# A decoder block on eight cores: gates and retention keys ahead of half of the query blocks, the third key ahead of the memory scores

## The chip, the cores and the metric

The kernel runs on the 8 cores of one Trainium2 chip. The cores do not speak to each other: each computes 64 of the 512 tokens of the output. The metric is the device time in microseconds of the slowest core. The profile is that of core 1, which had the longest span.

## The reference

A sequence of 512 tokens of width 1024, with 16 learned tokens ahead, goes through one block of a decoder in float32:

```python
a = rmsnorm(h, norm1_w);  proj = a @ w_in            # mq mk mv mo rq rk rv rg gates
h_m = mlstm_heads(mq, mk, mv, i_pre, f_pre)          # 4 heads, matrix memory with gates
ret = retention_heads(rotary(rq), rotary(rk), rv)    # 4 heads, fixed decay
y = concat[head_norm(sigmoid(mo) * h_m), silu(rg) * head_norm(ret)] @ w_out
h = h + y
q = rmsnorm(h, norm2_w) @ peer_w_query               # product keys: 8 heads x 16 of 16384 experts
h = h + sum_k softmax(top)_k * gelu(u_k . x) * v_k   # u, v: gathered rows of two tables
out = rmsnorm(h, final_norm_w)
```

Each head has 128 columns. The heads are computed here in their attention form: scores of the core's 64 tokens with all (at most 544) tokens, weighted by a matrix of decays.

## The kernel before

Every core holds up to 544 tokens (padding, the learned tokens, all tokens up to its own) in five tiles: one of 32 rows (tile 0), four of 128 (tiles 1 to 4; the core's own tokens are the last of tile 4). The tiles are treated in the order 4, 0, 1, 2, 3. The program is written out by hand for each engine, with a semaphore for each hand-over, so every engine works in the order of its text.

**Loads.** SyncE issues all weight loads. Blocks of 128x1024 floats (512 KB) of the input projection go through `raw`, a ring of 8 places: 8 query blocks (`B_Q`), key block 0 of the retention (`B_KR[0]`), 4 turned memory-key blocks (`B_KM`), key blocks 1 to 3, 8 output gate blocks (`B_O`), and later 8 blocks of the output projection. The ring's order is the order of issue; a block is issued when the one 8 places ahead has been used: for a key block that is when its low part is made (`k_lo`), for the others a count of used blocks (`w_used`). The value blocks (`wv`) take the place of the turned tokens and are issued when the fourth key is done (`k_done`).

**Tokens.** For each tile ScalarE computes 1/rms (`token_rstd`, L467 to L469), VectorE norms the rows (L670), TensorE turns them (`turn_rows`, L972, into banks 0 to 3), ScalarE copies a rounded high part (`high_xt`, L460) and VectorE subtracts it for the low part (`low_xt`, L662). The rows themselves are split in the same way (`high_rows`, L476 and L477, on ScalarE, and L694 on VectorE) for the weighted tokens later.

**TensorE up to the scores.** Query blocks are multiplied with the own tokens (`own_columns_times`, L958) between the tile turns; then come the gate matmuls (L999), the transposes of the query rows (L1020), retention key 0 (`retention_keys`, 48 matmuls in L937: high x high, high x low, low x high), the turned queries of the memory heads (L1031), the first half of key 1, sixteen transposes (L1043), the second half of key 1, memory scores 0 (L937), gate spread 0 (L1066, L1069), memory scores 1, spread 1, retention scores 0 (L1081), keys 2 and 3, and then the turned probabilities (L1090), the output gate blocks (L958), the weighted tokens (L1116, L937), the heads (L1131) and the output projection (L1168). Keys 0 and 2 are written to banks 0 and 1, keys 1 and 3 to banks 2 and 3.

**Key splits.** The high part of a key block is made on ScalarE (`split_high`, L484), the low part on GpSimd (`split_low`, L412). ScalarE's text places key 0 among the token rows, key 1 behind the query rows, key 2 behind the memory queries, and key 3 behind the two decays:

```python
act.wait_ge(u_done, 1)
...
decay(0)
decay(1)
...
split_high(3)
high_probs(pm_h, p_turned, p_hi)
```

`decay(j)` (L529) is an exponential over what spread j wrote (`u_done`). VectorE runs the gate rows (L705 to L723), the low parts of the memory queries (L730), the rotary turn of each key (`turn_keys`, L741 to L743, `k_turned`), the weights of memory and retention (L764, L769).

**Experts.** The top 16 experts of each head are found on VectorE; GpSimd then issues 64 gathers (L438) of 128 rows of 8 KB from HBM, VectorE takes the dot products (L900), ScalarE gelu and a diagonal (L616, L621), TensorE adds the weighted rows (L1237).

Of the kernel before, what the change touches and what calls it, by code (L numbers as in the profile page):

```python
# [23 lines left out]
ALU = mybir.AluOpType  # L24
# [36 lines left out]
U_BANK = [0, 2]  # L61
# [52 lines left out]

def ring_use(b):

    if b < B_V:
        return b
    if B_WO <= b < B_PQ:
        return b - NH  # L120
    return None


RINGED = [b for b in range(B_END) if ring_use(b) is not None]


def mixer_peer_kernel(nc, x_keys, x_own_in, w_blocks, w_gates, gate_bias, head_gain_in, gain1_in, gain2_in, final_gain,
                      keys_in, consts_in, gate_consts, rope_in, ret_in, w_experts, out):
    ctx = ExitStack()
    with ctx:  # L130
# [119 lines left out]
        w_used, k_hi, k_lo, k_done, k_turned = (sem(n) for n in ("w_used", "k_hi", "k_lo", "k_done", "k_turned"))  # L250
# [86 lines left out]
        @block.sync  # L337
        def _(sp):
            def load_block(b):
                n = ring_use(b)  # L340
                if n >= RING:
                    before = RINGED[n - RING]
                    if before in B_KR:
                        sp.wait_ge(k_lo, B_KR.index(before) + 1)
                    else:
                        sp.wait_ge(w_used, blocks_used(before))
                sp.dma_start(raw[:, n % RING, :], w_blocks[b, :, :]).then_inc(w_loaded[n % RING], 16)  # L347

            def load_tokens(t):
                sp.dma_start(xf[0:ROWS[t], t, :], x_keys[tile_cols(t), :]).then_inc(x_loaded[t], 16)  # L350

            sp.dma_start(gain_row[:, :], gain1_in).then_inc(first_loaded, 16)
            load_tokens(KT - 1)
            load_tokens(0)
            load_tokens(1)
            load_block(B_Q)
            load_block(B_Q + 1)
            load_tokens(2)
            load_block(B_Q + 2)
            load_tokens(3)  # L360
            load_block(B_Q + 3)
            load_block(B_Q + 4)
            sp.dma_start(wg[:, :, :], w_gates).then_inc(wg_loaded, 16)
            sp.dma_start(gb[:, :], gate_bias).then_inc(wg_loaded, 16)
            for b in range(B_Q + 5, B_Q + KD):
                load_block(b)
            load_block(B_KR[0])
            sp.dma_start(consts[:, :], consts_in).then_inc(const_loaded, 16)
            sp.dma_start(gconst[:, :], gate_consts).then_inc(const_loaded, 16)
            for b in range(B_KM, B_KR_LAST):  # L370
                load_block(b)
            sp.dma_start(rope[:, :, :], rope_in).then_inc(rope_loaded, 16)
            for b in range(B_KR_LAST, B_O + 1):
# [34 lines left out]
        def _(pool):  # L408
# [13 lines left out]
            split_low(0)  # L422
# [21 lines left out]
        def _(act):  # L444
# [59 lines left out]
            for n in range(3):  # L504
                high_rows(n)
            act.wait_ge(w_used, KD)
            nc.scalar.copy(q_rows, ps[:, 4, :]).then_inc(q_rows_ready, 1)
            split_high(0)
            high_rows(3)
            high_rows(4)  # L510
            act.wait_ge(q_tr, 1)
            nc.scalar.copy(qT[:, :, :].rearrange("p g (h q) -> p h g q", q=NQ), ps[:, 5, :].rearrange("p (h g q) -> p h g q", g=2, q=NQ)).then_inc(q_ready, 1)
            split_high(1)

            act.wait_ge(g_an, 1)
            link(nc.scalar.activation(g_rows[:, 2, :], g_rows[:, 2, :], ACT.Exp))
            nc.scalar.activation(g_rows[:, 2, :], g_rows[:, 2, :], ACT.Ln, bias=1.0).then_inc(g_ln, 1)
            for b in range(4):
# [4 lines left out]
            split_high(2)  # L523
# [8 lines left out]
            link(nc.scalar.copy(own_col[:, 0:2], ps[:, 1, OWN_AT:OWN_AT + 2]))  # L532
            nc.scalar.activation(own_col[:, 2:4], ps[:, 1, OWN_AT + 2:OWN_AT + 4], ACT.Exp, scale=-1.0).then_inc(floor_ready, 1)
# [110 lines left out]
        def _(dve):  # L644
# [45 lines left out]
            for n, t in enumerate(NORM_OF):  # L690
                r = ROWS[t]
                dve.wait_ge(xn_hi, n + 1)
                low_rows = xn_h[THIRD_ROWS, t, :] if t == 0 else xn_l[:, t, :]
                nc.vector.tensor_tensor(low_rows, xf[0:r, t, :], xn_h[0:r, t, :].bitcast(F32), ALU.subtract).then_inc(xn_split, 1)  # L694


# [16 lines left out]
            link(nc.vector.memset(one, 1.0))  # L713

# [30 lines left out]
            for b in range(4):  # L745
                low_qp(b)

            dve.wait_ge(rope_loaded, 16)
            turn_keys(0)
            dve.wait_ge(q_ready, 1)  # L750
            for src, dst in ((high, low), (low, high)):
                nc.vector.tensor_tensor(per_head(tmp[dst, 0, :]), per_head(qT[src, 1, :]),
                                        rope[src, 1, OWN].unsqueeze(1).broadcast_to([P // 2, RH, NQ]), ALU.mult)
            link(nc.vector.tensor_tensor(per_head(qrot[:, :]), per_head(qT[:, 1, :]), rope[:, 0, OWN].unsqueeze(1).broadcast_to([P, RH, NQ]), ALU.mult))
            nc.vector.tensor_tensor(qrot[:, :], qrot[:, :], tmp[:, 0, :], ALU.add).then_inc(rot_ready, 1)
# [177 lines left out]
        def _(pe):  # L933
# [52 lines left out]
            own_columns_times(B_Q, 4, range(0, 2))  # L986
            turn_rows(2)
            own_columns_times(B_Q, 4, range(2, 3))
            turn_rows(3)
            own_columns_times(B_Q, 4, range(3, 5))  # L990
            turn_rows(4)
            own_columns_times(B_Q, 4, range(5, KD))
# [11 lines left out]
            def retention_keys(h, cs=range(2)):  # L1004
                pe.wait_ge(k_lo, h + 1)
                if h >= 2:
                    pe.wait_ge(k_turned, h - 1)
                    pe.wait_ge(d_exp, h - 1)
# [8 lines left out]

            pe.wait_ge(q_rows_ready, 1)
# [3 lines left out]
            retention_keys(0)  # L1022
# [12 lines left out]
            retention_keys(1, range(0, 1))  # L1035
# [10 lines left out]
            retention_keys(1, range(1, 2))  # L1046
# [10 lines left out]
            def spread_gates(j):  # L1057

                pe.wait_ge(k_turned, j + 1)
                if j == 0:  # L1060
                    pe.wait_ge(g_u, 1)
                    for odd in range(2):
                        part = slice(odd * NQ, (odd + 1) * NQ)
                        for n in range(2):
                            at = OWN_AT + 2 * n
                            nc.tensor.matmul(ps[part, 1, at:at + 2], own_rows[:, n, :], ident[0:MH, odd:MH:2], start=True, stop=True)  # L1066
# [33 lines left out]
            retention_keys(2)  # L1100
# [235 lines left out]
```

## Time and profile before

| | us |
|---|---|
| median of 3 runs | 357.1 (356.92 to 360.94) |
| profiled execution | 356.7 |
| its span on core 1, the slowest | 354.7 (cores 352.2 to 354.7) |
| TensorE matmuls busy | 257.7 (73%) |
| VectorE busy | 181.1 (51%) |
| ScalarE busy | 103.2 (29%) |
| GpSimd busy | 78.0 (22%) |
| DMA, mean over the span | 287 GB/s, 101.95 MB |

The span runs from the first to the last instruction of a core; the profiled execution's own time has 2.0 us more around it. All times in the rows further down are microseconds from the start of the span. A busy share is an average over stages with different limits, so the chain of waits and the order of time of each engine say more than the table.

### The profile page before, as it was taken

The numbers are of one execution on the slowest core, as the hardware profiler recorded it, in microseconds if no ns is written. First come the engines' busy times: TensorE is split into PE (matmuls) and PEld (weight loads), VectorE is DVE, ScalarE is ACT, GpSimd is POOL, SyncE is SP. The second block draws the span as 40 slices with busy tenths as digits, with TensorE's granted clock in tenths as the row PEclk, the third lists the DMA queues.
The fourth block names the chain that finished last, engine by engine and source line by source line (L and its number), as shares of the span: only waits on it lengthen the run. The fifth ranks groups of instructions, "written<-read, shape, count | busy, mean of one in ns | idle before, by whom it ended". The sixth has DMA issues, their size and how long they took to land.

```text
span 354.7 us, 3606 instructions; the slowest of 8 cores (352.2 to 354.7 us)
## 1 busy us (share of the span) xinstructions
PE 257.7 (73%) x1316; PEld 127.3 (36%) x1316; DVE 181.1 (51%) x412; ACT 103.2 (29%) x258; POOL 78.0 (22%) x76
## 2 busy tenths in 40 slices
PE   4979999999999989697555645466627566666663
PEld 1537699894999825352101001011001010010100
DVE  0768896135612023899444489344499343344340
ACT  4666531102222123117222224222143222222123
POOL 1002220200000001713634322433214533331000
PEclk9999999999999999799756555855556755555555
DMA  6999984017999993799999999999999999999971
GB/s 185 310 327 333 311 215 156 3 61 218 300 334 345 330 323 139 237 309 333 344 344 346 337 347 339 340 341 319 332 341 345 343 340 347 337 336 346 317 255 30
DMA packets 19468, 101.95 MB, mean 287 GB/s; under 512 B 2261, under 2 KB 2517, under 8 KB 11258
## 3 DMA queue, kind: packets, MB, share of 16 engines
q0 software_dynamic: 9216, 67.11, 55.7%
q1 hardware_dynamic: 10154, 34.47, 30.2%
q8 instruction: 10, 0.16, 0.2%
q10 hardware_dynamic: 80, 0.13, 0.1%
q14 instruction: 8, 0.07, 0.0%
HBM read 101.45 MB, written 0.26 MB: 287 GB/s over the span
## 4 chain that ended last, share of the span: by engine, by line
DMA 48%; PE 32%; DVE 8%; ACT 4%; issue 2%; POOL 2%; SPq 1%; DVEq 0%; POOLq 0%
DMA rows<-in_w_experts,eidx 44%; PE ps L937 15%; PE ps L1237 5%; DMA raw<-in_w_blocks 4%; DVE rows L900 3%; PE ps L958 2%; PE ps L1131 2%; PE ps L1168 2%; POOL rows L438 2%; ACT xn_h L477 1%; PE ps L1196 1%; PE ps L1031 1%; ACT diag L621 1%; SPq L347 1%; PE ps L1116 1%
## 5 line engine op out<-in xcount | busy, mean ns | idle before, releaser
L1237 PE MATMUL ps<-rows,diag 128*64 128x512 f32 x256 | 110.4, 970 | 75.6 <-ACT diag L621 75.1
L900 DVE SCALAR_TENSOR_TENSOR rows<-rows,hg 128x1024 f32<-128x1024 f32 x64 | 77.7, 1226 | 86.7 <-DMA rows<-in_w_experts,eidx 86.7
L438 POOL DMA_INDIRECT rows<-in_w_experts,eidx x64 | 67.3, 1052 | 184.4 <-PE ps L1237 107.7
L1237 PEld LDWEIGHTS ps<-rows,diag 128*64 128x64 f32 x256 | 18.4, 191 | 166.8 <-ACT diag L621 164.1
L616 ACT ACTIVATE acts<-dots,rstd 128x1 f32<-128x1 f32 x64 | 18.9, 295 | 124.1 <-DVE rows L900 124.1
L621 ACT ACTIVATE diag<-gmask,acts 128x64 f32<-128x64 f32 x64 | 22.3, 349 | 2.1
L412 POOL TENSOR_TENSOR wk_l<-raw,wk_h 128x1024 fp32r<-128x1024 f32 x4 | 9.5, 2382 | 59.0 <-ACT wk_h L484 59.0
L937 PE MATMUL ps<-xt_h,wk_h 128*128 128x272 f32 x64 | 18.8, 294 | 0.9 <-POOL wk_l L412 0.9
L958 PE MATMUL ps<-raw,xq 128*64 128x512 f32 x64 | 17.2, 663 | 2.2 <-DMA raw<-in_w_blocks 2.1
L937 PE MATMUL ps<-xt_h,wk_l 128*128 128x272 f32 x64 | 18.5, 289 | 0.0
L937 PE MATMUL ps<-xt_l,wk_h 128*128 128x272 f32 x64 | 18.4, 288 | 0.0
L937 PEld LDWEIGHTS ps<-xt_h,wk_h 128*128 128x128 f32 x64 | 12.0, 188 | 2.3 <-issue 1.2
L937 PEld LDWEIGHTS ps<-xt_l,wk_h 128*128 128x128 f32 x64 | 12.1, 188 | 0.0
L937 PEld LDWEIGHTS ps<-xt_h,wk_l 128*128 128x128 f32 x64 | 12.0, 188 | 0.0
L670 DVE SCALAR_TENSOR_TENSOR xf<-xf,rstd,ps 128x1024 f32<-128x1024 f32 (+2 forms) x6 | 6.5, 1098 | 8.9 <-ACT rstd L469 8.8
L546 ACT COPY paT<-ps 128x512 f32<-128x512 f32 x8 | 4.7, 587 | 18.4 <-PE ps L937 18.4
L937 PE MATMUL ps<-xt_h,qp_h 128*128 128x272 f32 x32 | 9.3, 291 | 0.0
L1196 PE MATMUL ps<-wv,xt 128*64 128x256 f32 x64 | 9.3, 456 | 0.0
L937 PE MATMUL ps<-xt_h,qp_l 128*128 128x272 f32 x32 | 9.3, 290 | 0.0
L937 PE MATMUL ps<-xt_l,qp_h 128*128 128x272 f32 x32 | 9.2, 288 | 0.0
L937 PE MATMUL ps<-pm_h,xn_h 128*128 128x256 f32 x32 | 9.1, 283 | 0.0
L937 PE MATMUL ps<-pr_h,xn_h 128*128 128x256 f32 x32 | 9.1, 283 | 0.0
(215 smaller groups left out, 387.7 us busy)
## 6 DMA issues: line engine op xcount, KB each, us to landing
raw<-in_w_blocks SPq DMA_DIRECT2D x32, 512.0 KB, 14.3
wv<-in_w_blocks SPq DMA_DIRECT2D x16, 512.0 KB, 11.1
pq<-in_w_blocks SPq DMA_DIRECT2D x8, 512.0 KB, 11.2
xf<-in_x_keys SPq DMA_DIRECT2D x4, 512.0 KB, 8.3
rows<-in_w_experts,eidx POOLq DMA_INDIRECT x64, 23.2
rope<-in_rope SPq DMA_DIRECT2D x1, 544.0 KB, 14.0
ret<-in_ret SPq DMA_DIRECT2D x1, 544.0 KB, 10.1
wg<-in_w_gates SPq DMA_DIRECT2D x1, 256.0 KB, 13.8
```

The lines of the kernel that those rows point to most:

```text
L412: nc.gpsimd.tensor_tensor(wk_l[:, h % 2, :], raw[:, ring_use(B_KR[h]) % RING, :], wk_h[:, h % 2, :].bitcast(F32), ALU.subtract).then_inc(k ...
L438: nc.gpsimd.indirect_dma_start(out=rows[:, n % GRING, :, :].rearrange("p a d -> p (a d)"), out_offset=None, in_=w_experts, in_offset=bass. ...
L616: link(nc.scalar.activation(acts[:, i, k:k + 1], dots[:, i, k:k + 1], ACT.Gelu, scale=norm2))
L621: nc.scalar.mul(diag[:, n % DRING, :], gmask[:, i % 2, k, :], acts[:, i, k:k + 1]).then_inc(diag_ready, 1)
L670: nc.vector.scalar_tensor_tensor(xf[0:r, t, cols], xf[0:r, t, cols], rstd[0:r, t:t + 1], gain1[0:r, cols], ALU.mult, ALU.mult).then_inc(do ...
L900: nc.vector.scalar_tensor_tensor(rows[:, n % GRING, 0, :], rows[:, n % GRING, 0, :], 1.0, hg[:, :], ALU.mult, ALU.mult, accum_out=dots[:, ...
L937: ins = nc.tensor.matmul(out_ap, s_, m_, start=first and i == 0, stop=last and i == 2)
L958: ins = nc.tensor.matmul(column_tile(bank, half), xq[:, k, :], w[:, half * 512:(half + 1) * 512], start=k == 0, stop=k == KD - 1)
L1131: ins = nc.tensor.matmul(column_tile(V_BANK[g], odd)[:, pair(j)], paT[:, g, k, h * NQ:(h + 1) * NQ], w[h][:, k * P:(k + 1) * P], start=k = ...
L1168: ins = nc.tensor.matmul(column_tile(0, half), y[:, h, :], w[:, half * 512:(half + 1) * 512], start=False, stop=h == NH - 1)
L1196: ins = nc.tensor.matmul(column_tile(4 + i % 2, second)[:, 0:2 * P], xt2[:, 2 * part + k // 2, k % 2, :], w[second][:, 2 * k * P:2 * (k + ...
L1237: ins = nc.tensor.matmul(column_tile(6, half), diag[:, n % DRING, :], rows[:, n % GRING, 1, half * 512:(half + 1) * 512], start=False, sto ...
```

## The change

Six things are done together.

- SyncE's order of loads: token tiles 2 and 3 (the last two), gate weights and bias come one to three query blocks sooner; key blocks 0 and 1 are loaded ahead of query blocks 3 and 4. The ring's order (`RINGED`) follows.
- TensorE: only query blocks 0 to 3 are multiplied ahead of the gate matmuls; key 0 follows the gates, then query blocks 4 to 7, then key 1 with the transposes of the query rows between its halves, the turned queries, and key 2, with the sixteen transposes between its halves, ahead of the memory scores. Key 3 alone stays behind retention scores 0.
- The low part of key 0 is made on VectorE (`k_first`), so GpSimd makes three, and `k_lo` counts keys 1 to 3.
- ScalarE: key 0 is split right behind the last tile, key 1 behind two of the row copies, key 2 between the query rows and the turned queries; the rest of the row copies stand behind the gate exponentials. The high split of key 3 stays where it was.
- VectorE: two row subtractions ahead of the gate rows, one inside them, two behind them; the low parts of the memory queries behind the turn of key 0 and of the queries.
- Both gate spreads use banks 2 and 3 (`U_BANK`), since key 2 now lies in 0 and 1; spread 0 waits for two turned keys, spread 1 for the first decay, key 3 for the second decay.

```diff
-U_BANK = [0, 2]
+U_BANK = [2, 2]
...
+RINGED = [*range(B_Q, B_Q + 3), B_KR[0], B_Q + 3, B_KR[1], *range(B_Q + 4, B_Q + KD), *range(B_KM, B_KM + MH), *B_KR[2:],
+          *range(B_O, B_V), *range(B_WO, B_PQ)]
...
-                    if before in B_KR:
-                        sp.wait_ge(k_lo, B_KR.index(before) + 1)
+                    if before == B_KR[0]:
+                        sp.wait_ge(k_first, 1)
+                    elif before in B_KR:
+                        sp.wait_ge(k_lo, B_KR.index(before))
...
             load_block(B_Q)
+            load_tokens(2)
             load_block(B_Q + 1)
-            load_tokens(2)
-            load_block(B_Q + 2)
             load_tokens(3)
-            load_block(B_Q + 3)
-            load_block(B_Q + 4)
             sp.dma_start(wg[:, :, :], w_gates).then_inc(wg_loaded, 16)
             sp.dma_start(gb[:, :], gate_bias).then_inc(wg_loaded, 16)
-            for b in range(B_Q + 5, B_Q + KD):
-                load_block(b)
+            load_block(B_Q + 2)
             load_block(B_KR[0])
+            load_block(B_Q + 3)
             sp.dma_start(consts[:, :], consts_in).then_inc(const_loaded, 16)
             sp.dma_start(gconst[:, :], gate_consts).then_inc(const_loaded, 16)
+            load_block(B_KR[1])
+            for b in range(B_Q + 4, B_Q + KD):
+                load_block(b)
...
-            split_low(0)
             split_low(1)
...
             high_xt(4)
-            for n in range(3):
-                high_rows(n)
-            act.wait_ge(w_used, KD)
-            nc.scalar.copy(q_rows, ps[:, 4, :]).then_inc(q_rows_ready, 1)
             split_high(0)
-            high_rows(3)
-            high_rows(4)
-            act.wait_ge(q_tr, 1)
-            nc.scalar.copy(qT[:, :, :].rearrange("p g (h q) -> p h g q", q=NQ), ps[:, 5, :].rearrange("p (h g q) -> p h g q", g=2, q=NQ)).then_inc(q_ready, 1)
+            high_rows(0)
+            high_rows(1)
             split_high(1)
+            high_rows(2)
...
+            high_rows(3)
+            high_rows(4)
+            act.wait_ge(w_used, KD)
+            nc.scalar.copy(q_rows, ps[:, 4, :]).then_inc(q_rows_ready, 1)
+            split_high(2)
+            act.wait_ge(q_tr, 1)
...
-            split_high(2)
...
+            dve.wait_ge(k_hi, 1)
+            nc.vector.tensor_tensor(wk_l[:, 0, :], raw[:, ring_use(B_KR[0]) % RING, :], wk_h[:, 0, :].bitcast(F32), ALU.subtract).then_inc(k_first, 1)
+            low_tokens(0)
+            low_tokens(1)
...
+            low_tokens(2)
...
-            for b in range(4):
-                low_qp(b)
-
+            low_tokens(3)
+            low_tokens(4)
             dve.wait_ge(rope_loaded, 16)
+            dve.wait_ge(xn_split, KT)
             turn_keys(0)
...
+            for b in range(4):
+                low_qp(b)
             turn_keys(1)
...
-            own_columns_times(B_Q, 4, range(0, 2))
+            own_columns_times(B_Q, 4, range(0, 1))
             turn_rows(2)
+            own_columns_times(B_Q, 4, range(1, 2))
+            turn_rows(3)
             own_columns_times(B_Q, 4, range(2, 3))
-            turn_rows(3)
-            own_columns_times(B_Q, 4, range(3, 5))
             turn_rows(4)
-            own_columns_times(B_Q, 4, range(5, KD))
+            own_columns_times(B_Q, 4, range(3, 4))
...
             def retention_keys(h, cs=range(2)):
-                pe.wait_ge(k_lo, h + 1)
+                pe.wait_ge(*((k_lo, h) if h else (k_first, 1)))
                 if h >= 2:
                     pe.wait_ge(k_turned, h - 1)
-                    pe.wait_ge(d_exp, h - 1)
+                if h == 3:
+                    pe.wait_ge(d_exp, 2)
...
+            retention_keys(0)
+            own_columns_times(B_Q, 4, range(4, KD))
+            retention_keys(1, range(0, 1))
             pe.wait_ge(q_rows_ready, 1)
...
-            retention_keys(0)
+            retention_keys(1, range(1, 2))
...
-            retention_keys(1, range(0, 1))
+            retention_keys(2, range(0, 1))
...
-            retention_keys(1, range(1, 2))
+            retention_keys(2, range(1, 2))
...
-                pe.wait_ge(k_turned, j + 1)
-                if j == 0:
+                if j == 1:
+                    pe.wait_ge(d_exp, 1)
+                else:
+                    pe.wait_ge(k_turned, 2)
...
             retention_scores(0)
-            retention_keys(2)
             retention_keys(3)
```

## Rows read from the trace of the kernel before

**Rows 1.** The page's chain that ended last, shares of the span by line.
```profile
DMA rows<-in_w_experts,eidx 44%; PE ps L937 15%; PE ps L1237 5%; DMA raw<-in_w_blocks 4%; DVE rows L900 3%; PE ps L958 2%; PE ps L1131 2%; PE ps L1168 2%; POOL rows L438 2%; ACT xn_h L477 1%; PE ps L1196 1%; PE ps L1031 1%; ACT diag L621 1%; SPq L347 1%; PE ps L1116 1%
```

**Rows 2.** The chain in order of time, core 1: start, duration, what.
```profile
6.30 15.45 DMA raw<-in_w_blocks
...
67.33 12.28 PE ps L937 x96
...
80.71 7.02 PE ps L958 x32
...
149.53 21.94 DMA rows<-in_w_experts,eidx
```

**Rows 3.** TensorE in order of time, core 1: start, duration, instruction, [idle before <-releaser].
```profile
11.83 3.68 PE L958 MATMUL ps<-raw,xq 128*64 128x512 f32 x8
...
21.79 1.08 PE L958 MATMUL ps<-raw,xq 128*64 128x512 f32 x4 [1.29 <-DMA raw<-in_w_blocks]
22.80 1.09 PE L972 MATMUL ps<-ident,xf 128*128 128x128 f32 x8
...
27.31 0.39 PE L999 MATMUL ps<-xt_h,wg_split 128*128 128x272 f32 x1
...
31.42 0.60 PE L1020 MATMUL ps<-ident,hx 128*128 128x128 f32 x4
32.90 0.39 PE L937 MATMUL ps<-xt_h,wk_h 128*128 128x272 f32 x1 [0.88 <-POOL wk_l L412]
...
39.81 3.65 PE L1031 MATMUL ps<-raw,qT 128*64 128x512 f32 x16 [0.61 <-DVE g_rows L712]
```

**Rows 4.** ScalarE in order of time, core 1, the last tile's copy.
```profile
23.93 1.01 ACT L460 CAST xt_h<-ps 128x1024 fp32r<-128x1024 f32 x1 [0.64 <-PE ps L972]
```

**Rows 5.** VectorE in order of time, core 1, 19 to 54 us.
```profile
19.38 1.28 DVE L670 SCALAR_TENSOR_TENSOR xf<-xf,rstd,ps 128x1024 f32<-128x1024 f32 x1 [0.30 <-ACT rstd L469]
...
24.97 1.22 DVE L662 TENSOR_TENSOR xt_l<-ps,xt_h 128x1024 fp32r<-128x1024 f32 x1 [0.96 <-ACT xt_h L460]
...
31.38 3.69 DVE L694 TENSOR_TENSOR xn_l<-xf,xn_h 128x1024 fp32r<-128x1024 f32 x2 [0.85 <-ACT xn_h L477]
35.10 2.00 DVE L705 TENSOR_SCALAR g_rows<-ps,gb 4x272 f32<-4x272 f32 x4
...
48.06 0.21 DVE L723 TENSOR_TENSOR own_rows<-g_rows 4x64 f32<-4x64 f32 x1
...
50.81 1.46 DVE L741 TENSOR_TENSOR kshift<-ps,rope 64x544 f32<-64x544 f32 x2
...
53.04 0.72 DVE L743 TENSOR_TENSOR krot<-krot,kshift 128x544 f32<-128x544 f32 x1
```

**Rows 6.** The page's DMA issues (us to landing), then busy time by stretch.
```profile
raw<-in_w_blocks SPq DMA_DIRECT2D x32, 512.0 KB, 14.3
...
22.00:32.40 10.40, 9.70 (x60) 5.92 (x56) 6.52 (x6) 9.06 (x11) 1.92 (x1) 1.00 0.99 335
```

**Rows 7.** TensorE, ScalarE and GpSimd in order of time, core 1, around key splits.
```profile
66.19 1.14 PE L1081 MATMUL ps<-krot,qrot 128*64 128x272 f32 x8
66.30 0.72 ACT L529 ACTIVATE prob<-ps,own_col 128x544 f32<-128x544 f32 x1 [6.37 <-PE ps L1069]
66.92 1.04 ACT L484 CAST wk_h<-raw 128x1024 fp32r<-128x1024 f32 x1
30.48 2.37 POOL L412 TENSOR_TENSOR wk_l<-raw,wk_h 128x1024 fp32r<-128x1024 f32 x1 [28.61 <-ACT wk_h L484]
...
68.03 2.41 POOL L412 TENSOR_TENSOR wk_l<-raw,wk_h 128x1024 fp32r<-128x1024 f32 x1 [15.41 <-ACT wk_h L484]
```

**Rows 8.** A gap on core 1; clock (third from last) by stretch, core 1, core 6.
```profile
146.53 0.69 PE L1204 MATMUL ps<-ident,query_rows 128*128 128x128 f32 x2 [3.34 <-ACT query_rows L583]
...
144.00:156.00 12.00, 8.61 (x46) 5.09 (x46) 10.12 (x54) 2.65 (x11) 6.05 (x7) 0.72 0.99 302
...
144.00:156.00 12.00, 9.01 (x58) 5.50 (x60) 9.57 (x50) 3.27 (x14) 5.16 (x6) 0.86 0.99 298
```

More of the change, by code:

```diff
@@ L112, in blocks_used @@
     return b + 1 if b < B_KM else b if b < B_KR_LAST else b + 1 - RH
+RINGED = [*range(B_Q, B_Q + 3), B_KR[0], B_Q + 3, B_KR[1], *range(B_Q + 4, B_Q + KD), *range(B_KM, B_KM + MH), *B_KR[2:],
+          *range(B_O, B_V), *range(B_WO, B_PQ)]
 def ring_use(b):
[L117 to L124, printed above, removed]
+    return RINGED.index(b) if b in RINGED else None
 def mixer_peer_kernel(nc, x_keys, x_own_in, w_blocks, w_gates, gate_bias, head_gain_in, gain1_in, gain2_in, final_gain,
@@ L249, in mixer_peer_kernel @@
         wv_loaded = [sem(f"wv_loaded{g}") for g in range(2)]
-        w_used, k_hi, k_lo, k_done, k_turned = (sem(n) for n in ("w_used", "k_hi", "k_lo", "k_done", "k_turned"))
+        w_used, k_hi, k_first, k_lo, k_done, k_turned = (sem(n) for n in ("w_used", "k_hi", "k_first", "k_lo", "k_done", "k_turned"))
         act_step, dve_step = sem("act_step"), sem("dve_step")
@@ L372, in _ @@
             sp.dma_start(rope[:, :, :], rope_in).then_inc(rope_loaded, 16)
-            for b in range(B_KR_LAST, B_O + 1):
+            for b in (*B_KR[2:], B_O):
                 load_block(b)
@@ L517, in _ @@
             nc.scalar.activation(g_rows[:, 2, :], g_rows[:, 2, :], ACT.Ln, bias=1.0).then_inc(g_ln, 1)
+            high_rows(3)
[4 more added lines that the diff above has]
+            act.wait_ge(q_tr, 1)
+            nc.scalar.copy(qT[:, :, :].rearrange("p g (h q) -> p h g q", q=NQ), ps[:, 5, :].rearrange("p (h g q) -> p h g q", g=2, q=NQ)).then_inc(q_ready, 1)
             for b in range(4):
@@ L531, in _ @@
             act.wait_ge(u_done, 1)
-            link(nc.scalar.copy(own_col[:, 0:2], ps[:, 1, OWN_AT:OWN_AT + 2]))
-            nc.scalar.activation(own_col[:, 2:4], ps[:, 1, OWN_AT + 2:OWN_AT + 4], ACT.Exp, scale=-1.0).then_inc(floor_ready, 1)
+            link(nc.scalar.copy(own_col[:, 0:2], ps[:, 3, OWN_AT:OWN_AT + 2]))
+            nc.scalar.activation(own_col[:, 2:4], ps[:, 3, OWN_AT + 2:OWN_AT + 4], ACT.Exp, scale=-1.0).then_inc(floor_ready, 1)
             decay(0)
@@ L689, in _, with low_tokens @@
             low_xt(4)
-            for n, t in enumerate(NORM_OF):
-                r = ROWS[t]
+            def low_tokens(n):
+                t = NORM_OF[n]
                 dve.wait_ge(xn_hi, n + 1)
                 low_rows = xn_h[THIRD_ROWS, t, :] if t == 0 else xn_l[:, t, :]
-                nc.vector.tensor_tensor(low_rows, xf[0:r, t, :], xn_h[0:r, t, :].bitcast(F32), ALU.subtract).then_inc(xn_split, 1)
+                nc.vector.tensor_tensor(low_rows, xf[0:ROWS[t], t, :], xn_h[0:ROWS[t], t, :].bitcast(F32), ALU.subtract).then_inc(xn_split, 1)
+            dve.wait_ge(k_hi, 1)
+            nc.vector.tensor_tensor(wk_l[:, 0, :], raw[:, ring_use(B_KR[0]) % RING, :], wk_h[:, 0, :].bitcast(F32), ALU.subtract).then_inc(k_first, 1)
+            low_tokens(0)
+            low_tokens(1)
             gi, gf, gt, one = (g_rows[:, n, :] for n in range(4))
@@ L751, in _ @@
             for src, dst in ((high, low), (low, high)):
-                nc.vector.tensor_tensor(per_head(tmp[dst, 0, :]), per_head(qT[src, 1, :]),
+                nc.vector.tensor_tensor(per_head(prob[dst, 0, 0:HQ]), per_head(qT[src, 1, :]),
                                         rope[src, 1, OWN].unsqueeze(1).broadcast_to([P // 2, RH, NQ]), ALU.mult)
             link(nc.vector.tensor_tensor(per_head(qrot[:, :]), per_head(qT[:, 1, :]), rope[:, 0, OWN].unsqueeze(1).broadcast_to([P, RH, NQ]), ALU.mult))
-            nc.vector.tensor_tensor(qrot[:, :], qrot[:, :], tmp[:, 0, :], ALU.add).then_inc(rot_ready, 1)
+            nc.vector.tensor_tensor(qrot[:, :], qrot[:, :], prob[:, 0, 0:HQ], ALU.add).then_inc(rot_ready, 1)
+            for b in range(4):
+                low_qp(b)
             turn_keys(1)
@@ L1065, in spread_gates @@
                             at = OWN_AT + 2 * n
-                            nc.tensor.matmul(ps[part, 1, at:at + 2], own_rows[:, n, :], ident[0:MH, odd:MH:2], start=True, stop=True)
+                            nc.tensor.matmul(ps[part, 3, at:at + 2], own_rows[:, n, :], ident[0:MH, odd:MH:2], start=True, stop=True)
                 at = TOK + 2 * j * P + NQ
```

## Prediction

> **What bounds the kernel.** I read the chain that ended last first. Its largest share is the gather of expert rows from HBM [rows 1], which begins once the first experts are routed and then runs at the pace of the DMA engines [rows 2]. Nothing in the change touches the gathers, so a shift of the moment at which they begin is passed on to the end one for one. Ahead of them the chain has two parts. Up to about 43 us it goes back and forth: loaded blocks, token tiles, splits and gate rows. From 43.4 us on it is TensorE, through the retention keys, memory scores, the weighted tokens and the heads; the last two keys are one unbroken piece that ends at 67.33 + 12.28 = 79.61 us [rows 2]. So the question is: when does the last retention key end in the new order? All that follows (the turned probabilities, the eight output gate blocks, the loads of the value blocks, which wait for the fourth key) hangs on that moment and keeps its own order.
>
> The second view is TensorE's order of time up to 43 us [rows 3]. It waits for a query block before 21.79 us (1.29 us idle), turns the last token tile only behind that block, at 22.80, starts the gate matmuls at 27.31 behind the eighth query block, waits 0.88 us for the low part of key 0 and 0.61 us for the gate rows on VectorE (until 39.81). These are the gaps that the change can close.
>
> **The change, part by part.** Every term is a shift of the end of the last key against 79.61 us.
>
> *Gates start earlier.* Only four query blocks stand ahead of the gates now, and the last tile is turned ahead of the fourth. Its rows are normed by 19.38 + 1.28 = 20.66 us [rows 5]; from the turn to the low part of the tile it took from 22.80 [rows 3] to 24.97 + 1.22 = 26.19 us [rows 5], that is 3.39 us, with ScalarE's copy at 23.93 in it [rows 4]. From 20.66 that gives 24.05. The fourth block is the fifth load of 512 KB beside the tokens, the gate weights and key 0: counted in bytes, its place in SyncE's order is 256 KB behind that of the block used at 21.79, which is 0.8 us at 335 GB/s [rows 6]; with 1.08 us of work it is through by about 23.6, so the tile decides. Against this stands a new gap behind the first block: the second tile's successor is normed no earlier than before, while one block of cover is gone. The first eight matmuls took 3.68 us where later fours took 1.08 [rows 3]: TensorE starts at half rate though the granted clock reads 1.00, and a gap there can make it stay so for one tile turn and one block more, some 0.8 us. I take 24.3 us for the start of the gates, 3.0 us earlier (bounds: 23.4, if the earlier token loads, one block or 1.6 us ahead, count in full for half of it, and 24.9). Term: -3.0 (-3.9 to -2.4).
>
> *Four query blocks move behind key 0.* They are work that TensorE did ahead of the gates and now does behind them: 4/8 of 7.02 us, the price of eight such blocks in one piece [rows 2], is 3.5 us; with the 1.08 us of a block by itself it is 4.3. Term: +3.5 (to +4.3).
>
> *Gaps that close.* Key 0 no longer waits: its high part is split right behind the last tile and its low part is made on VectorE (about 1.2 us, as the token subtractions [rows 5]) under the gate matmuls, which last from 27.31 to 31.42, 4.1 us. Key 1 stands between key 0 and the turned queries, so these find the gate rows ready. Term: -0.88 - 0.61 = -1.5.
>
> *Third key ahead of the scores, transposes between the halves of a key.* The order changes and the work does not: 0, provided that its inputs are there. TensorE needs 6.1 (a key, half of 12.28) + 3.5 + 6.1 + 0.5 (four transposes, 0.60 with their end) + 3.6 (turned queries) [rows 2, 3] = 19.8 us from the end of the gates to key 2. VectorE needs, from the first gate row to the last one, 35.10 to 48.06 + 0.21 = 13.2 us, then two token subtractions of 1.22, which the change puts ahead of the turn (a third fills the former wait for the logarithm), then the turn of key 0, 50.81 to 53.04 + 0.72, 2.95 us [rows 5]: 18.6 us. The slack is 1.2 us, so nothing is paid. The block of key 2 is issued when the fifth query block is used (about 35.5 us), with the last turned-query block and the rope table ahead of it. A block takes 14.3 us from issue to landing in a full queue [rows 6], but most of that is queueing: in order of bytes it lands near 41 us. ScalarE then splits it in 1.04 and GpSimd in 2.4 [rows 7], by 44.5; key 2 is wanted at about 48. If it came late, ScalarE's wait would also hold the copy of the turned queries behind it, which TensorE wants at about 45: cover of 3 us. SyncE's new waits (low parts of keys 0 and 1, the query blocks) fall while more than 5 us of loads are still queued. The two decays now share banks 2 and 3, so the second spread waits for the first decay; the memory scores between them, as many matmuls as a key and so 6.1 us, cover its 0.72 [rows 7]. VectorE turns key 1 behind the four query subtractions, 2.95 us under the first 6.1 us of memory scores. Each of these: 0.
>
> *A new wait ahead of the last key.* This is the term that I did not expect from the description. ScalarE's program keeps the high split of key 3 behind both decays, and the second decay waits for the second spread. In the profile: spread done, decay at 66.30, split of key 3 at 66.92, GpSimd's low part from 68.03 to 68.03 + 2.41 = 70.44 [rows 7], 4.15 us from the spread. Nobody waits for that now, since key 2 (6.1 us) runs in between. The change takes key 2 away from there. Between the second spread and key 3 only the retention scores are left, 66.19 to 67.33 [rows 7], of which 1.06 lie behind the spread. TensorE then idles 4.15 - 1.06 = 3.1 us. Queued behind it are the last key, the turned probabilities and all the rest; SyncE waits on the same low part for the eighth output gate block and on the fourth key for the value blocks, which move with it. Term: +3.1.
>
> For the low part the Trainium skill speaks against the change: GPSIMD Engine Reference, section 1 (its table of specifications), says that GpSimd's SBUF interface is shared with VectorE and that the two contend when VectorE has two SBUF inputs, as the turn of key 2 would have beside this split; by that rule the 3.1 us would be an underestimate. The trace disagrees at the size that matters: the low part of key 0 ran beside VectorE's two-input token subtraction at 31.38 [rows 5] and took 2.37 us, the one at 68.03, with VectorE mostly idle, 2.41 [rows 7].
>
> *The clock behind that gap.* The nearest row is one later gap of 3.34 us [rows 8]. From 144 to 156 us the mean granted clock is 0.72 on this core and 0.86 on core 6 [rows 8]; between the two levels, 2.4 and 1.2 GHz, that is 12 x 0.28 / 0.5 = 6.7 and 3.4 us at 1.2 GHz. A gap of 3.1 us ahead of a dense stage is close to it. I take the shorter stretch, because dense matmuls follow at once; less the part that falls into the gap, half of what is left is lost: +1.4 (0, as after the 1.29 us gap, to 3.3).
>
> Sum: -3.0 + 3.5 - 1.5 + 3.1 + 1.4 = +3.5 us. On the profiled execution's 356.7 us (span 354.7) that is 360.2; the median of the runs is 0.4 us above that execution, so 360.6 us.
>
> **Rivals.** (a) *The wait, but no fall of the clock.* The gap is a little shorter than the one on record, and may be cut by a matmul whose record is missing. +2.1 us: 359.2. Chance 0.24. (b) *No wait: the low part is ready.* Then the change is worth -3.0 + 3.5 - 1.5 = -1.0 us, 356.1, a gain too small to tell. It would need the split ahead of the decays, and ScalarE works in order; for it speaks only that I may misread what the second spread waits for. Chance 0.08. (c) *Slower beyond the clear bound.* The half rate of the start holds through the gates, since TensorE has less to do between the tile turns. Gates of 4.1 us would take up to 8.2: +3.5 + 4.1 = +7.6, 364.7. It decides from the point where the half rate lasts beyond 24 us instead of the 15 or so of now; against it: the present order also waits there, and the block at 21.79 still takes 1.08. Chance 0.04, with another 0.04 for smaller losses of this kind up to 364. (d) *The change does nothing*, because the gathers absorb it: they would have to wait for something not shifted, and no row shows such a thing. It lies within the range of the others and has no chance of its own.
>
> **How the numbers follow.** The likeliest, wait and clock, has 0.60 and its own range is 359.2 to 362.4. To hold 8 in 10 the range takes in (a) with the early start of the gates and most of the upper bounds: 357.6 to 362.9; (b) and (c) stay outside. By the same cases faster by over 2% (under 350.0) has 0.01, slower by over 2% (over 364.2) 0.04, within 2% 0.95. Two per cent, 7.1 us, is about what a measurement of this kernel can tell from no change, so that the forecast is a small loss within it.
>
> **What would show it.** In the new profile: the first gate matmul near 24.3 us; no idle time of TensorE ahead of key 0, the turned queries and both halves of key 2; then one idle piece of about 3.1 us, put down to GpSimd's low part, ahead of the last key, and a granted clock under 1.00 in the stretch behind it; the last key's end at 82 to 84 us on this core; the first gather later by the same amount. The forecast is wrong if the idle piece is missing or short, if a gap appears ahead of key 2 or of the first matmul of the gates, or if the time from the first gather to the end differs from before by over 1 us.

## The result and the profile after

The changed kernel takes 362.99 us (median of 10 runs, 362.41 to 380.49) against 357.01 us of the kernel before on the same chip: 1.0158 times as long, 95% interval 1.013 to 1.0186, or +5.6 us by that ratio and +6.0 by the medians. (The 380.49 us is one execution in which the four cores of one die had a lowered granted clock; the ratio leaves it out.) The forecast was +3.5 us, 360.6, with a range up to 362.9, which is +5.8: the measurement lies at the very top of the range, above the 362.4 that the likeliest case alone allowed. Direction and place of the loss were right; one gain, the earlier gates, was put too large and one loss, the clock, too small. The profiled execution took 363.1 us.

The cores first. In the profile after, they differ more, and another one is the slowest. Columns: span, mean granted clock.

```profile
core 0: 361.0 us, clock 0.757
core 1: 357.1 us, clock 0.764
...
core 6: 358.0 us, clock 0.755
```

Before, the spans lay between 352.2 and 354.7 us; now they lie between 357.1 and 361.0. Core 1, whose rows the prediction rests on, lost 2.4 us; core 0 lost 7.8 and sets the time of this execution. Which core is the slowest changes from one execution to the next.

Next the chain of core 0 in order of time (start, duration, what), from the end of memory scores 1 to the output gate blocks; it answers to [rows 2, 7].

```profile
72.00 1.12 PE ps L1082 x4
73.12 0.02 issue
73.15 0.02 ACT prob L528
73.17 0.59 issue
73.76 1.04 ACT wk_h L482
74.80 0.07 issue
74.87 2.35 POOL wk_l L411
77.22 0.04 issue
77.27 8.95 PE ps L944 x48
86.22 1.09 PE ps L1103 x10
```

Before, nothing but TensorE stood in this stretch. Now the chain leaves it behind the second gate spread (73.12), goes through the decay, ScalarE's high part of key 3 and GpSimd's low part, and comes back at 77.27. That is 4.15 us, the prediction's figure. The key behind it takes 8.95 us for 48 matmuls, where 96 took 12.28 [rows 2]. (The decay at L528 takes 0.72 us; the chain shows most of it as issue.) TensorE's own rows show the idle part and the rate:

```profile
73.04 1.14 PE L1094 MATMUL ps<-krot,qrot 128*64 128x272 f32 x8
77.27 0.59 PE L944 MATMUL ps<-xt_h,wk_h 128*128 128x272 f32 x1 [3.09 <-POOL wk_l L411]
77.66 0.43 PE L944 MATMUL ps<-xt_l,wk_h 128*128 128x272 f32 x1
```

3.09 us idle, and matmuls of 0.43 us where those of the same shape take 0.29 at full rate (as in the first experiment's rows below). The granted clock (third from last) by stretch, core 0, first the stretch of the key in the kernel before, then three of the changed kernel:

```profile
75.00:90.00 15.00, 15.00 (x99) 9.65 (x98) 7.74 (x14) 2.60 (x5) 0.00 (x0) 1.00 0.67 217
...
60.00:75.00 15.00, 14.18 (x107) 12.32 (x105) 2.11 (x8) 2.59 (x5) 0.13 (x1) 1.00 0.09 34
75.00:90.00 15.00, 12.73 (x72) 10.82 (x74) 5.32 (x10) 1.74 (x3) 2.21 (x1) 0.77 0.20 60
90.00:105.00 15.00, 15.00 (x112) 11.54 (x109) 9.36 (x11) 3.77 (x7) 0.00 (x0) 1.00 0.95 292
```

Between 2.4 and 1.2 GHz a mean of 0.77 over 15 us is 15 x 0.23 / 0.5 = 6.9 us at 1.2 GHz, most of it inside the key; before, it was 1.00 on every core in both stretches.

The start, to be laid beside [rows 3]:

```profile
9.49 2.93 PE L979 MATMUL ps<-ident,xf 128*128 128x128 f32 x16 [3.33 <-DVE xf L669]
12.35 1.98 PE L965 MATMUL ps<-raw,xq 128*64 128x512 f32 x4
15.82 1.97 PE L979 MATMUL ps<-ident,xf 128*128 128x128 f32 x8 [1.50 <-DVE xf L669]
17.72 1.98 PE L965 MATMUL ps<-raw,xq 128*64 128x512 f32 x4
19.63 1.97 PE L979 MATMUL ps<-ident,xf 128*128 128x128 f32 x8
...
26.19 0.36 PE L1006 MATMUL ps<-xt_h,wg_split 128*128 128x272 f32 x1 [1.44 <-DVE xt_l L661]
```

The gap behind the first block is there, and behind it two turns take 1.97 us each and a block 1.98, where later ones took 1.09 and 1.08 [rows 3]. The gates start at 26.19 on this core and at 24.19 on core 1.

Where the time went, as means over the eight cores of one profiled execution each (start of an event, us):

| | before | after | change |
|---|---|---|---|
| first gate matmul | 26.99 | 24.87 | -2.1 |
| retention scores 0 | 65.26 | 71.72 | +6.5 |
| turned probabilities (key 3 done) | 78.52 | 84.29 | +5.8 |
| first gather | 139.78 | 145.54 | +5.8 |
| first gather to the end | 213.9 | 214.0 | +0.1 |

From the gates to the retention scores it is 8.6 us more: 6.1 of key 2 and 3.6 of four query blocks, less some 1.1 us of gaps that closed (0.9 of it idle time of TensorE in the trace). From there to the end of key 3 it is 0.7 us less: 6.1 less for key 2, 3.2 more until key 3 starts (3.1 of it idle) and 2.2 more for the clock: from its first matmul to the first turned probability key 3 takes 8.34 us as a mean, and 6.15 with the clock at its full rate (first experiment below). Behind that the new kernel repeats the old one to 0.1 us.

### The profile page after: what moved, and what is told of

The parts are those of the page before. It is cut to its first block, busy times and chain, and to the rows that moved or that the text cites. A ratio compares the mean times of both kernels' runs of the same rounds, so it can differ in the third digit from the quotient of the medians.

```text
span 361.0 us, 3607 instructions; the slowest of 8 cores (357.1 to 361.0 us)
## 1 busy us (share of the span) xinstructions
PE 260.5 (72%) x1316; PEld 130.2 (36%) x1316; DVE 179.6 (50%) x413; ACT 103.4 (29%) x258; POOL 82.3 (23%) x75
## 4 chain that ended last, share of the span: by engine, by line
DMA 45%; PE 37%; DVE 7%; ACT 4%; issue 3%; POOL 2%; SPq 0%; POOLq 0%; DVEq 0%
DMA rows<-in_w_experts,eidx 43%; PE ps L944 17%; PE ps L965 4%; PE ps L1249 3%; DVE rows L907 3%; PE ps L1143 2%; PE ps L1180 2%; PE ps L979 2%; POOL rows L436 2%; DMA xf<-in_x_keys 2%; PE ps L1006 1%; PE ps L1208 1%; PE ps L1042 1%; ACT diag L620 1%; POOL wk_l L411 1%
## 5 line engine op out<-in xcount | busy, mean ns | idle before, releaser
L436 POOL DMA_INDIRECT rows<-in_w_experts,eidx x64 | 71.8, 1122 | 181.4 <-PE ps L1249 104.4
L944 PE MATMUL ps<-xt_h,wk_h 128*128 128x272 f32 x64 | 20.2, 316 | 3.1 <-POOL wk_l L411 3.1
L944 PE MATMUL ps<-xt_h,wk_l 128*128 128x272 f32 x64 | 19.6, 307 | 0.0
L944 PE MATMUL ps<-xt_l,wk_h 128*128 128x272 f32 x64 | 19.6, 306 | 0.0
L944 PEld LDWEIGHTS ps<-xt_h,wk_h 128*128 128x128 f32 x64 | 13.3, 208 | 5.2 <-POOL wk_l L411 3.6
L944 PEld LDWEIGHTS ps<-xt_l,wk_h 128*128 128x128 f32 x64 | 13.4, 209 | 0.0
L944 PEld LDWEIGHTS ps<-xt_h,wk_l 128*128 128x128 f32 x64 | 13.2, 207 | 0.0
L979 PE MATMUL ps<-ident,xf 128*128 128x128 f32 (+1 forms) x40 | 8.0, 370 | 4.8 <-DVE xf L669 4.8
L979 PEld LDWEIGHTS ps<-ident,xf 128*128 128x128 f32 (+1 forms) x40 | 6.5, 205 | 10.8 <-issue 7.3
```

Source lines behind the costliest of these rows:

```text
L436: nc.gpsimd.indirect_dma_start(out=rows[:, n % GRING, :, :].rearrange("p a d -> p (a d)"), out_offset=None, in_=w_experts, in_offset=bass. ...
L944: ins = nc.tensor.matmul(out_ap, s_, m_, start=first and i == 0, stop=last and i == 2)
L979: ins = nc.tensor.transpose(ps[:, 2 * (n % 2) + k // 4, (k % 4) * P:(k % 4) * P + r], xf[0:r, t, k * P:(k + 1) * P], ident[0:r, 0:r])
```

## The experiments

Each run of several rounds is given as its ratio to the kernel before in the same session; chips differ (before took 359.81 us in the first session of four kernels and 356.44 in the second), so ratios are compared, not times. On the chip of the first four most cores also had a lowered granted clock, 0.81 to 0.98, from 90 to 105 us, and cores 6 and 7 one of 0.81 from 40 to 50 us in three of the four, in stages that these experiments do not touch. That makes their absolute times longer than expected; the kernel before was slower there too, but there is no trace of it from that chip to show the same clock.

**Key 3 split early.**

```diff
             for b in range(4):
                 high_qp(b)
+            split_high(3)
...
-            split_high(3)
             high_probs(pm_h, p_turned, p_hi)
```

> Changed kernel with one edit: ScalarE makes the high part of key 3 right behind the memory queries' high parts instead of behind the second decay, so GpSimd has the low part long before TensorE wants it. Theory (the wait of 3.1 us ahead of the last key, and the stretch at 1.2 GHz behind it, are one cause): the idle piece is gone, the granted clock from 60 to 90 us is 1.00 on all cores, and both parts of the loss go, 3.1 us and some 2.3 us: 357.6 us. Rival A (the clock falls from the load of the stage, not from the gap): only 3.1 us go: 359.9 us, clock still 0.89 to 0.94. Rival B (the loss sits in the first 45 us, the late wait is given back by something else): 362 us or more.

Measured: 1.0018 (0.9997 to 1.0038), 360.26 us. Against the changed kernel's 1.0158 that is 1.4% or 5.0 us less, give or take 1.2 by the two intervals; expected were 5.4. Core 0, the end of the retention scores and the first matmuls of key 3, without a gap and at full rate:

```profile
71.08 1.14 PE L1094 MATMUL ps<-krot,qrot 128*64 128x272 f32 x8
72.14 0.40 PE L944 MATMUL ps<-xt_h,wk_h 128*128 128x272 f32 x1
72.38 0.29 PE L944 MATMUL ps<-xt_l,wk_h 128*128 128x272 f32 x1
```

Key 3 takes 6.15 us on every core; the clock from 60 to 90 us is 0.98 to 0.99 instead of 0.89 to 0.94 (what is missing lies behind 75 us). Rivals A and B fall: nearly the whole loss is one misplaced instruction. What is left, +0.2%, is the rest of the change, and its interval includes no difference.

**The gap filled with work.**

```diff
+                if j == 0:
+                    for again in range(3):
+                        for c in range(2):
+                            for odd in range(2):
+                                ins = nc.tensor.matmul(ps[odd * NQ:(odd + 1) * NQ, R_BANK[0] + c, 0:KHALF], qrot[:, odd * NQ:(odd + 1) * NQ],
+                                                       krot[:, odd, c * KHALF:(c + 1) * KHALF], start=True, stop=True)
                 ins.then_inc(sr_done, 1)
```

> Changed kernel with 24 more matmuls: retention scores 0 are computed four times over into the same banks (the last time with the same result for heads 0 and 1 as the first), so that TensorE works through the time in which it waits for key 3's low part. The wait for the low part stays. Theory: the last key starts when it did (within 0.2 us), its 48 matmuls take 6.1 us instead of 7.8 to 8.9, and the time is 360.7 us. Rival A (the clock falls whatever TensorE does there): 363.0 us with the same clock of 0.89 to 0.94 from 60 to 90 us. Rival C (extra work lowers the clock further): over 363.5 us.

Measured: 1.0087 (1.006 to 1.0113), that is 0.7% or 2.5 us less than the changed kernel, with 24 matmuls more. TensorE around the wait, on the slowest core (4), and the clock there:

```profile
71.24 1.14 PE L1094 MATMUL ps<-krot,qrot 128*64 128x272 f32 x8
72.21 2.92 PE L1100 MATMUL ps<-krot,qrot 128*64 128x272 f32 x24
75.48 0.39 PE L944 MATMUL ps<-xt_h,wk_h 128*128 128x272 f32 x1 [0.35 <-POOL wk_l L411]
```

```profile
75.00:90.00 15.00, 14.65 (x96) 9.67 (x96) 8.55 (x14) 1.81 (x4) 0.42 (x1) 1.00 0.54 151
```

Key 3 still starts 4.24 us behind the retention scores' start, as in the changed kernel (73.04 to 77.27, 4.23), but takes 6.1 us. This parts the loss in two and shows that the fall of the clock is caused by the idle time ahead of it. It costs 2.2 us by the traces and 2.5 by the runs, whose intervals leave 1.4 us either way; the wait itself is the 3.1 us of the trace.

**Two blocks ahead of the third tile.**

```diff
-            own_columns_times(B_Q, 4, range(0, 1))
+            own_columns_times(B_Q, 4, range(0, 2))
             turn_rows(2)
-            own_columns_times(B_Q, 4, range(1, 2))
             turn_rows(3)
```

> Changed kernel, but query blocks 0 and 1 stand together ahead of the third tile's turn, as before the change, and turns 3 and 4 of the order follow each other; four blocks ahead of the gates as in the changed kernel. Theory (the idle 1.5 us behind the first block keeps TensorE at half rate for a turn and a block more, which puts off the last tile and so the gates): gates start 0.5 to 1.2 us earlier on the mean of the cores, 362.2 us. Rival (the chain of token tiles through ScalarE decides alone, TensorE's rate does not matter there): 363.0 us and the same start of the gates.

Measured: 1.0149 (1.0105 to 1.0193), no difference from 1.0158; the gates start at 24.91 on the mean of the cores, as in the changed kernel (24.87). Core 1:

```profile
10.73 1.98 PE L965 MATMUL ps<-raw,xq 128*64 128x512 f32 x4
13.49 1.97 PE L965 MATMUL ps<-raw,xq 128*64 128x512 f32 x4 [0.78 <-DMA raw<-in_w_blocks]
15.39 3.21 PE L979 MATMUL ps<-ident,xf 128*128 128x128 f32 x16
18.54 1.08 PE L965 MATMUL ps<-raw,xq 128*64 128x512 f32 x4
21.30 1.09 PE L979 MATMUL ps<-ident,xf 128*128 128x128 f32 x8 [1.68 <-DVE xf L669]
```

My theory fell. Five profiled executions with the changed kernel's own start (this one's neighbours and the changed kernel twice) have their gates at 24.3 to 24.9 us as means, so 24.91 is no gain. The first block is now followed by a wait for the second, and the last tile is still normed late (1.68 us idle; 1.1 to 2.1 on all cores), though TensorE is ahead. The half rate of the start does not set the gates; the tokens do.

**A shorter gap.** The low part of key 3 on VectorE:

```diff
-            split_low(3)
...
             weigh_memory(1)
+            dve.wait_ge(k_hi, RH)
+            nc.vector.tensor_tensor(wk_l[:, 1, :], raw[:, ring_use(B_KR[3]) % RING, :], wk_h[:, 1, :].bitcast(F32), ALU.subtract).then_inc(k_lo, 1)
```

> Changed kernel, but the low part of key 3 is made on VectorE (about 1.2 us) instead of GpSimd (2.35 us), behind the second memory weights. The idle piece ahead of the last key becomes 2.0 us instead of 3.1. Theory: 1.1 us less of waiting, and the clock still falls on most cores: 361.8 us. Rival (a gap of 2 us is too short for the clock to fall, as the early ones of 1.3 us were): 359.6 us with a clock of 1.00 from 60 to 90 us.

Measured: 1.0103 (1.0081 to 1.0125), 2.0 us less than the changed kernel; 1.2 were expected by the theory and 3.4 by the rival. TensorE on core 0 ahead of key 3, and below it the busy time from 75 to 90 us on core 0 and on core 1, which has the same gap of 1.93 us:

```profile
73.14 0.59 PE L945 MATMUL ps<-xt_h,wk_h 128*128 128x272 f32 x1 [1.93 <-DVE wk_l L808]
```

```profile
75.00:90.00 15.00, 15.00 (x84) 10.32 (x84) 6.58 (x12) 1.73 (x3) 0.00 (x0) 0.86 0.40 120
...
75.00:90.00 15.00, 15.00 (x99) 9.65 (x97) 8.04 (x14) 2.60 (x5) 0.00 (x0) 1.00 0.65 214
```

The same gap lowers the clock on six cores and not on cores 1 and 4. From its first matmul to the first turned probability key 3 takes 7.4 us as a mean, against 8.34 with the longer gap: the shorter gap saves its own 1.2 us and about 1.0 us of clock, 2.1 together, which agrees with the runs. The theory had left the second part out, and the rival had wanted all of it.

**The changed kernel again**, as a base for the next three.

> The changed kernel itself once more, on the chip of the next three and beside the same runs of the kernel before, so that they are compared with it and not with its runs on another chip. Expected: 1.015 times the kernel before.

Measured: 1.0161 (1.0119 to 1.0203). The gates start at 24.39 on the mean of its cores, key 3 ends at 83.74.

**All eight query blocks ahead again**, with key 3 split early:

```diff
-RINGED = [*range(B_Q, B_Q + 3), B_KR[0], B_Q + 3, B_KR[1], *range(B_Q + 4, B_Q + KD), *range(B_KM, B_KM + MH), *B_KR[2:],
+RINGED = [*range(B_Q, B_Q + KD), B_KR[0], B_KR[1], *range(B_KM, B_KM + MH), *B_KR[2:],
...
-            own_columns_times(B_Q, 4, range(3, 4))
+            own_columns_times(B_Q, 4, range(5, KD))
...
             retention_keys(0)
-            own_columns_times(B_Q, 4, range(4, KD))
```

(Blocks and loads between the tile turns as in the kernel before.)

> Changed kernel with key 3 split early (as in the first experiment) and all eight query blocks again loaded and multiplied ahead of the gates, key blocks 0 and 1 loaded behind them; the rest of the new order stays (low part of key 0 on VectorE, key 1 around the transposes, key 2 ahead of the scores). Theory (the half order moves 3.5 us of work behind the gates and gains only the 2.1 us by which these start earlier): gates near 27.0 us again, no wait behind them, 1.4 us faster than the first experiment, 0.997 of the kernel before. Rival (the early gates are what closes the later gaps, so undoing them brings a wait for key 1 or the gate rows back): no faster than the first experiment, 1.002.

Measured: 1.0515 (1.046 to 1.057). Far off, and beyond the rival too. Several things are in it. The gates start at 26.80, as expected, but on core 0 TensorE then waits twice, for the copy of the query rows and ahead of key 2, with the clock of the stretch around the second wait below:

```profile
40.94 0.66 PE L1031 MATMUL ps<-ident,hx 128*128 128x128 f32 x4 [0.97 <-ACT hx L515]
...
52.36 0.57 PE L945 MATMUL ps<-xt_h,wk_h 128*128 128x272 f32 x1 [4.18 <-DVE krot L749]
```

```profile
50.00:60.00 10.00, 7.64 (x44) 7.67 (x45) 4.81 (x9) 1.57 (x4) 0.00 (x0) 0.66 0.51 117
```

Key 2 needs the bank of key 0, and so VectorE's turn of key 0, which stands behind the gate rows; without four query blocks in between, TensorE is there 3.5 us sooner against a slack that I had put at 1.2. The two waits are 0.97 and 4.18 us here; over the cores the first is 0.7 to 2.1 us and the second 4.2, but 2.6 on core 6. They bring a stretch at 1.2 GHz with them. On cores 0, 1, 6 and 7 key 3 ends at 84.1 to 85.6 us, where in the first experiment's undisturbed cores 0 to 3 it ended at 78.3 to 79.8. The spans of cores 0, 1, 6 and 7 are 357.8 to 359.9 us. Cores 2 to 5 fall to a granted clock of 0.81 at about 66 us, hold it beyond 140, and have spans of 371 to 374 us, and the 5% measures mostly that. All six executions of this version have two to four such cores, and so have two of the six of the changed kernel on this chip, but none of the twelve of either of the next two versions; whether the waits bring it on is open, so the 5% is no price of the waits. What stands are the waits: with the third key ahead, the late query blocks are the cover of VectorE's gate rows and of ScalarE's copy.

**Token tiles earlier**, with key 3 split early:

```diff
             token_rstd(1)
+            token_rstd(2)
...
             high_xt(0)
-            token_rstd(2)
             high_xt(1)
             token_rstd(3)
-            high_xt(2)
             token_rstd(4)
+            high_xt(2)
             high_xt(3)
...
-            low_xt(0)
             norm_rows(2)
+            low_xt(0)
             low_xt(1)
             norm_rows(3)
-            low_xt(2)
             norm_rows(4)
+            low_xt(2)
             low_xt(3)
```

> Changed kernel with key 3 split early, and the 1/rms of the third and fifth token tile computed on ScalarE ahead of the copies that wait for TensorE (VectorE norms them as much earlier). Theory (with four query blocks ahead, the chain of token tiles sets the start of the gates): gates start 1.0 to 1.6 us earlier on the mean of the cores, 0.998 of the kernel before. Rival (the fourth query block's landing sets it): gates within 0.4 us of 24.9, 1.002.

Measured: 0.9975 (0.9954 to 0.9996), 355.46 us against 356.44: the one version below both kernels, by 0.25% against the kernel before, with an interval that ends just under 1. The gates start at 23.34 on the mean of the cores, 1.5 us ahead of the changed kernel's 24.87 and 1.05 ahead of its second profile. On seven cores they still wait for the low part of the last tile; on core 0 the fourth block's landing is what comes last now:

```profile
19.15 1.06 PE L979 MATMUL ps<-ident,xf 128*128 128x128 f32 x8 [0.64 <-DVE xt_l L661]
...
21.50 1.97 PE L965 MATMUL ps<-raw,xq 128*64 128x512 f32 x4 [1.29 <-DMA raw<-in_w_blocks]
23.40 0.60 PE L1006 MATMUL ps<-xt_h,wg_split 128*128 128x272 f32 x1
23.79 0.43 PE L1006 MATMUL ps<-xt_l,wg_split 128*128 128x272 f32 x1
```

**The same edit in the kernel before.**

> The kernel before with the same edit to the token tiles alone. Theory (there the eighth query block's landing sets the start of the gates, not the tokens): gates within 0.3 us of 27.0, 1.000. Rival (the tokens set it in both): gates 1.0 us or more earlier, 0.997.

Measured: 1.0003 (0.9974 to 1.0032), gates at 27.15 (26.99 without the edit). So the same edit is worth nothing where the eighth query block sets the gates and 1.0 to 1.5 us where the tokens do.

## Why the prediction was right or wrong

*Gates start earlier (-3.0 us).* Too large: -2.1 in the first profile and -2.6 in the second, as means, and -1.2 on the slowest core (27.43 to 26.19). For core 1, whose rows I had used, the working was right step by step: the last tile normed at 20.59 us (20.66 foreseen), the fourth block through at 23.01 (23.6), the gates at 24.19 (24.3). That the number fits so closely is in part luck: core 1's first tile was turned at 8.40 us in this execution and at 9.32 in the second profile, and there its gates started at 25.11. What failed is to carry one core of one execution over to all. Before, the gates start at 26.59 to 27.53 us on all cores whatever their first tile does, for they wait for the eighth query block; after, 23.77 to 26.19, and 15.8 to 16.7 us behind the first tile's turn on each core. A late first tile, harmless before, is now on the path. The experiments with the token tiles show this chain; the one with two blocks together shows that the half rate behind the first gap, which I had priced at up to 0.8 us, is not what sets it.

*Four query blocks behind key 0 (+3.5).* Right: they take 3.58 to 3.65 us there.

*Gaps that close (-1.5).* Right on core 1; elsewhere the gaps were smaller, 0.6 to 1.1 us of idle time and 0.9 on the mean of all cores.

*Third key ahead of the scores (0).* Right for the order itself: no wait ahead of key 2 on any core. The experiment with eight blocks shows how near it was: without the blocks moved behind the gates the slack of 1.2 us is gone.

*New wait ahead of the last key (+3.1).* Right: 3.09 to 3.10 us idle on all cores, and gone with the early split.

*The clock behind the gap (+1.4).* The mechanism was right and the size too small: 2.2 us as a mean, 1.5 to 2.6 by core, 2.5 by the runs with the filled gap. I had taken the shorter of the two stretches on record because dense matmuls follow. Two cores, 1 and 3, had that stretch (3.3 us) and lost 1.5 us; on the other six it lasted some 6.9 us, like the longer one [rows 8]. On core 0 the granted clock was still 0.50 from 77.3 to 83.0, although matmuls ran there without a gap.

Together: -2.1 + 3.6 - 1.1 + 3.2 + 2.2 = +5.8 us as means, as in the table, against 5.6 to 6.0 in the runs. Three terms erred in the same direction, by 0.9, 0.4 and 0.8 us. On core 1 alone the first gather moved from 140.71 to 144.17, by 3.5 us, the forecast's own number; its span grew by only 2.4 because the time from the first gather to the end was 1.1 us shorter there, which the mean of the cores does not show.

*GpSimd beside VectorE.* I held the trace against the rule of the Trainium skill (GPSIMD Engine Reference, section 1) and misread it. The row that I took for two engines side by side shows one of them held up: the two subtractions of 3.69 us [rows 5] take 2.34 elsewhere. For the split of key 3 the duration was 2.35 us, as expected, but VectorE's next instruction with two SBUF inputs, the last of the turn of key 2, began 0.6 us behind its end, so nothing was put to the test there. The split of key 2 contradicts me (below).

*The rivals.* The wait without the clock: not so, the clock fell on all eight cores. No wait: not so. Half rate through the gates: two turns and a block more ran at half rate on core 0, the gates did not; in the version with early tokens they did begin at half rate on core 0 (0.43 us each), and took 0.7 us longer than on the other cores. Gathers that absorb the shift: not so, the rest takes 214.0 us against 213.9.

## What to carry to other kernels

When work that stood between a producer's text position and its consumer is moved away, look where that producer stands in its own engine's order: the copy for key 3 could stand behind two exponentials as long as key 2 covered it, and moving one line gave back 5 of 6 us. Price an idle piece of TensorE ahead of dense matmuls at its length and a stretch at half clock, here 3.1 + 2.2 us. And when a change takes away the wait that all cores share, read the start of every core, since the slowest one sets the time.

## What the runs showed of the hardware that was not expected

**GpSimd and VectorE hold each other up.** The split of key 2 on GpSimd, 128x1024, took 4.55 us on core 0 of the changed kernel against 2.35 for key 3. GpSimd's rows, then VectorE's beside the first:

```profile
42.70 4.55 POOL L411 TENSOR_TENSOR wk_l<-raw,wk_h 128x1024 fp32r<-128x1024 f32 x1 [10.37 <-ACT wk_h L482]
74.87 2.34 POOL L411 TENSOR_TENSOR wk_l<-raw,wk_h 128x1024 fp32r<-128x1024 f32 x1 [27.62 <-ACT wk_h L482]
```

```profile
42.65 2.34 DVE L694 TENSOR_TENSOR xn_l<-xf,xn_h 128x1024 fp32r<-128x1024 f32 x2
45.08 1.46 DVE L746 TENSOR_TENSOR kshift<-ps,rope 64x544 f32<-64x544 f32 x2
```

VectorE's pair of two-input subtractions had begun 0.05 us earlier and took its usual time, 2.34; GpSimd's took 2.2 us too long. Where GpSimd begins first, VectorE waits. In the version with eight blocks ahead, core 0, a split ran from 41.91 for 2.75 us (a VectorE instruction that ended at 42.40 overlaps its start, which would account for the 0.4 us over its usual 2.35), and VectorE's 4x544 multiplication with two inputs in SBUF took 2.80 us where its like takes 0.71:

```profile
41.69 0.71 DVE L725 TENSOR_TENSOR g_rows<-g_rows 4x544 f32<-4x544 f32 x1
42.44 2.80 DVE L726 TENSOR_TENSOR g_rows<-g_rows,gconst 4x544 f32<-4x544 f32 x1
```

The Trainium skill, GPSIMD Engine Reference, section 1, states that GpSimd shares its SBUF interfaces with VectorE and contends with VectorE instructions that have two SBUF inputs. These rows agree, and they show who waits: the one that began second. The row that I had set against it, GpSimd's 2.37 us beside a subtraction, had GpSimd begin first, at 30.48, so GpSimd could not show the loss. VectorE did, in the kernel before, core 1:

```profile
31.38 2.55 DVE L694 TENSOR_TENSOR xn_l<-xf,xn_h 128x1024 fp32r<-128x1024 f32 x1 [0.85 <-ACT xn_h L477]
```

That is 1.3 us more than the 1.21 to 1.23 us of the same instruction alone, and it stands ahead of the gate rows. In the changed kernel it was hidden: the slowed split ended at 47.25 us and key 2 began at 50.31. With eight blocks ahead, VectorE's 2.1 us stand in the chain of gate rows that key 2 waited for; an estimate from these rows, which no run tested by itself, makes them half of its 4.18 us.

**The clock falls behind shorter gaps than the prediction had rows for.** 3.09 us lowered it on all eight cores, 1.93 us on six of eight, and 24 matmuls put into the gap kept it at 1.00. In the version with early tokens even waits of 0.64 and 1.29 us, 2.35 us apart, were followed by a fall on core 0 (the block behind them took 1.97 us, the mean clock from 20 to 30 us was 0.83), while the kernel before had 1.29 us at the same place without one. The length of a gap alone does not decide it in these rows.
